# Modulation passes spread over three homes, lag matrices moved on chip, state copies ahead of the router's rows, in a hybrid S5, Fourier and expert layer

**Profiler page.** One profiled execution on the slowest core, in us unless ns is written; L12 is line 12 of the kernel. 1 busy time (PEld: TensorE's weight loads), 2 busy tenths in 40 slices (PEclk: granted clock), 3 DMA queues, 4 the chain that ended last, 5 costly groups with the idle time before them and its releaser, 6 DMA issues.

```text
span 1158.3 us, 32675 instructions
## 1 busy us (share of the span) xinstructions
PE 933.1 (81%) x14126; PEld 553.6 (48%) x14127; DVE 339.1 (29%) x832; ACT 232.7 (20%) x389; POOL 14.8 (1%) x15
## 2 busy tenths in 40 slices
PE   3896479989999686999596969999966899686863
PEld 1574156545555353555353535555533555353432
DVE  7889332432222121222121212222211122121213
ACT  4456231201111110121010101111101111011111
POOL 2000000100000000000000000000000000000000
PEclk9998779879999998999998989999988999899996
DMA  9704999889999999999999999999999999999996
GB/s 382 294 2 113 396 339 385 364 339 415 426 426 427 426 427 427 426 427 427 425 425 425 426 425 427 426 426 425 427 426 427 426 426 427 426 427 426 426 427 218
DMA packets 41746, 451.94 MB, mean 390 GB/s; under 512 B 4330, under 2 KB 4682, under 8 KB 6170
## 3 DMA queue, kind: packets, MB, share of 16 engines
q1 hardware_dynamic: 40842, 449.89, 93.5%
q10 hardware_dynamic: 880, 1.71, 0.7%
HBM read 449.05 MB, written 2.52 MB: 390 GB/s over the span
## 4 chain that ended last, share of the span: by engine, by line
PE 46%; DMA 38%; DVE 9%; SPq 4%; issue 2%; ACT 1%; DVEq 0%; ACTq 0%
DMA ring<-in_w_down 33%; PE ps L921 20%; PE ps L952 11%; SPq L501 4%; DMA ring<-in_w_ada 3%; PE ps L853 3%; PE ps L793 2%; PE ps L573 2%; DMA Bt<-in_b 2%; PE ps L585 2%; PE ps L784 1%; DVE acts L1545 1%; DVE upc L1541 1%; DVE actT L1549 1%; DVE upc L1538 1%
## 5 line engine op out<-in xcount | busy, mean ns | idle before, releaser
L921 PE MATMUL ps<-ring,XT 128*32 128x256 f32 x6528 | 400.5, 397 | 75.0 <-DMA ring<-in_w_gate 38.6
L921 PEld LDWEIGHTS ps<-ring,XT 128*32 128x32 f32 x6528 | 216.2, 114 | 225.9 <-DMA ring<-in_w_up 46.2
L952 PE MATMUL ps<-ring,actT 128*32 128x256 f32 x3264 | 193.5, 386 | 34.4 <-DMA ring<-in_w_down 31.6
L952 PEld LDWEIGHTS ps<-ring,actT 128*32 128x32 f32 x3264 | 101.0, 111 | 113.2 <-DMA ring<-in_w_down 36.2
L1536 DVE TENSOR_SCALAR gcl<-ps 128x256 f32<-128x256 f32 x51 | 21.6, 424 | 271.3 <-PE ps L921 271.3
L1538 DVE TENSOR_SCALAR upc<-ps 128x256 f32<-128x256 f32 x51 | 21.6, 424 | 256.5 <-PE ps L921 256.5
L1198 ACT COPY selT<-ps 128x256 f32<-128x256 f32 x51 | 19.0, 372 | 337.1 <-PE ps L573 337.1
L1195 ACT ACT_TABLE_LOAD x51 | 65.4, 1283 | 3.1 <-DVEq L1499 2.3
L1195 ACT ACTIVATE sgm<-gcl 128x256 f32<-128x256 f32 x51 | 21.3, 417 | 209.0 <-DVE gcl L1536 209.0
L897 PE MATMUL ps<-ys,selT 32*128 32x256 f32 x832 | 61.8, 412 | 0.5 <-ACT ys L1200 0.5
L585 PE MATMUL ps<-ring,cs 128*32 128x256 f32 x352 | 32.7, 536 | 35.8 <-DMA ring<-in_w_ada 35.8
(11 more groups left out here) (254 smaller groups left out, 699.3 us busy)
## 6 DMA issues: line engine op xcount, KB each, us to landing
ring<-in_w_gate SPq DMA_DIRECT2D x64, 2048.0 KB, 30.4
ring<-in_w_up SPq DMA_DIRECT2D x64, 2048.0 KB, 35.9
ring<-in_w_down SPq DMA_DIRECT2D x64, 2048.0 KB, 39.6
ring<-in_w_ada SPq DMA_DIRECT2D x11, 2048.0 KB, 11.8
wout<-in_w_out SPq DMA_DIRECT2D x1, 4096.0 KB, 19.3
w<-in_w_in SPq DMA_DIRECT2D x2, 1536.0 KB, 22.2
wglu<-in_w_glu SPq DMA_DIRECT2D x1, 2304.0 KB, 20.0
spare<-in_w_ada SPq DMA_DIRECT2D x1, 2048.0 KB, 25.9
```

Of the source, the lines that this page charges most:

```text
L921: ins = pe.matmul(out[32 * fq:32 * fq + 32, :], XT[:, k % 2, (k // 2) * 32:(k // 2) * 32 + 32], w(i)[:, k % 4, fq * QU:(fq + 1) * QU], sta ...
L952: ins = pe.matmul(pY[32 * dq:32 * dq + 32, :], actT[:, k % 2, (k // 2) * 32:(k // 2) * 32 + 32], w(i)[:, k % 4, dq * QU:(dq + 1) * QU], st ...
```

**Starting point.**

| | us |
|---|---|
| median of three runs (1159.27 to 1164.09) | 1160.73 |
| the profiled execution | 1160.11 |
| its span, first to last instruction | 1158.3 |
| PE busy | 933.1 (81%) |
| DVE busy | 339.1 (29%) |
| ACT busy | 232.7 (20%) |
| bytes moved | 451.94 MB, mean 390 GB/s |
| mean granted TensorE clock | 0.938 of full |

**Computes.**

```python
mod = silu(cond) @ w_ada + b_ada                  # 1024 x 6144: shift1, scale1, gate1, shift2, scale2, gate2
h = rms_norm(x) * (1 + scale1) + shift1
u_s5, u_f = split(h @ w_in, 768)
for d in (forward, backward):                     # 48 groups of 16 channels, 64 complex states each
    s = scan(A, B @ u_s5)                         # over the 128 positions
    y += Re(C @ s)
y = d_skip * u_s5 + y
y_s5 = gelu(y) * sigmoid(gelu(y) @ w_glu)
y_f = blockdiag(w_fnet) applied to Re(fft2(u_f))
x = x + gate1 * (concat(y_s5, y_f) @ w_out)
h2 = rms_norm(x) * (1 + scale2) + shift2
top4 = top_k(h2 @ w_router + b_router, 4)         # of 32 experts
x = x + gate2 * sum_e comb_e * swiglu_e(h2)       # three 1024 x 1024 matrices for each expert
y = rms_norm(x)
```

**Modification.** Five things, in the order in which they run.

- **Modulation halves.** EARLY gives the eight later halves the homes 2, 0, 2, 0, 2, 1, 0, 2 (before 2, 2, 2, 0, 2, 0, 1, 2). SP issues them after the releases of project(1) and uf in new groups. PE runs (2, 0) behind U, (2, 1) and (3, 0) behind loc, (3, 1) behind uf, (4, 0) behind K and the last three behind yf.
- **Lag matrices.** kd_dram goes. Twenty DMAs copy rows of KK to rows of T in SBUF, ten issued by ACT for one group of channels and ten by SP for the other; in each ten, six after KK is complete and four (the lag 0 with the skip) after POOL's addition.
- **State copies.** ACT copies the first chunks' states before Z and between K's banks; the others follow ahead of what the router's rows need.
- **Router's rows.** PE turns the modulation rows behind fin, forms the row logits behind zT and spreads them between glu's second and third bank. ACT's copies for them follow.
- **Second norm and clearing.** ACT scales POOL's product by the norm, POOL adds the shift row into h2, DVE's modulate goes. The four output banks are cleared by ACT (identity by zero) and no longer by eight products on PE.

The diff, cut to its core:

```diff
@@ homes
-        EARLY = (((1, 0), 0), ((1, 1), 1), ((0, 0), 2), ((0, 1), SPARE), ((2, 0), 2), ((2, 1), 2), ((3, 0), 2), ((3, 1), 0),
-                 ((4, 0), 2), ((4, 1), 0), ((5, 0), 1), ((5, 1), 2))
+        EARLY = (((1, 0), 0), ((1, 1), 1), ((0, 0), 2), ((0, 1), SPARE), ((2, 0), 2), ((2, 1), 0), ((3, 0), 2), ((3, 1), 0),
+                 ((4, 0), 2), ((4, 1), 1), ((5, 0), 0), ((5, 1), 2))
@@ new helper
+        def lags(eng, g2, jj, i, n, x, m):
+
+            if n:
+                r0 = 64 * g2
+                eng.dma_start(T[r0 + 16 * jj:r0 + 16 * jj + 16, i:i + n, :, :].rearrange("p i k h -> p (i k h)"),
+                              KK[r0 + 16 * x:r0 + 16 * x + 16, m:m + n, :, :].rearrange("p m k h -> p (m k h)"))\
+                    .then_inc(sem("T_in"), 16)
@@ sync
-            for unit in ((2, 0), (2, 1), (3, 0)):
-                early(unit)
+            early((2, 0))
             sp.wait_ge(bank_full, first["u1"] + 2)
-            for unit in ((3, 1), (4, 0), (4, 1)):
+            for unit in ((2, 1), (3, 0), (3, 1), (4, 0)):
                 early(unit)
             sp.wait_ge(bank_full, first["uf"] + 1)
-            for unit in ((5, 0), (5, 1)):
+            for unit in ((4, 1), (5, 0), (5, 1)):
                 early(unit)
-            sp.wait_ge(bank_full, first["K"] + 4)
+            sp.wait_ge(sem("KK_ready"), 4)
+            for jj in range(CH):
+                lags(sp, 1, jj, 0, jj, 1, 5 - jj)
+                lags(sp, 1, jj, jj + 1, CH - 1 - jj, 0, 1)
+            sp.wait_ge(sem("skip_added"), 2)
+            for jj in range(CH):
+                lags(sp, 1, jj, jj, 1, 2, 0)
             load(wglu[:, :, :].rearrange("p k c -> p (k c)"), w_glu, "wglu_in")
             sp.wait_ge(bank_full, first["yf"] + 1)
             load(brt[:, :], b_router, "route_in")
-            sp.wait_ge(sem("kd_out"), 16 * 6)
+            sp.wait_ge(sem("T_in"), 16 * N_T)
@@ gpsimd, behind the product by the scale row
+                pool.wait_ge(sem("hr_ready"), tau + 1)
+                for b_ in range(2):
+                    h = slice(b_ * HALF, (b_ + 1) * HALF)
+                    natural = lambda a: a.rearrange("p (r kk k) -> p r kk k", kk=2, k=2)
+                    pool.tensor_tensor(h2[:, tau, h].rearrange("p (kk r k) -> p r kk k", kk=2, k=2), natural(h_mid[:, h]),
+                                       natural(rb[:, 1, h]), ALU.add).then_inc(sem("h2_ready"), 1)
@@ tensor: behind U, behind loc, behind uf, behind K, behind yf
+            pe.wait_ge(bank_drained[6], 1)
+            mod_half(2, 0)
...
+            mod_half(2, 1)
+            mod_half(3, 0)
             pe.wait_ge(sem("wfn_in"), 16)
...
+            mod_half(3, 1)
...
+            mod_half(4, 0)
             pe.wait_ge(sem("Zs_ready"), 2)
...
-            for j in range(2, 6):
-                for b_ in range(2):
-                    mod_half(j, b_)
-            pe.wait_ge(sem("T_in"), 16 * 8)
+            mod_half(4, 1)
+            mod_half(5, 0)
+            mod_half(5, 1)
+
+            pe.wait_ge(sem("T_in"), 16 * N_T)
@@ tensor: turn_rows moved behind fin, router's row products behind zT, and in glu's loop
+                if i == 1:
+                    pe.wait_ge(sem("lgr_ready"), 2)
+                    pe.matmul(ps[:, 6, 256:256 + NE + 2], C("ssel", slice(0, 2)), lgr[:, :], start=True, stop=True)\
+                        .then_inc(sem("lgc_full"), 1)
@@ tensor, ahead of the loop
-            for b_ in range(4):
-                pe.wait_ge(bank_drained[b_], uses[b_])
-                ins = pe.matmul(ps[:, b_, :].rearrange("p (a x) -> p a x", x=64), ident[0:32, :],
-                                ident[0:32, 64:128].unsqueeze(1).broadcast_to([32, 8, 64]), start=True, stop=True,
-                                skip_group_check=True)
-            ins.then_inc(sem("out_cleared"), 1)
@@ scalar, before Z and in K's loop
+            lay_states(0)
...
+                if i < 2:
+                    lay_states(4, (i,))
@@ scalar, behind K
-            for g2 in range(2):
-                windows_out(g2, 0, slice(1, 4), slice(4, 7))
-                windows_out(g2, 1, slice(2, 5), slice(0, 3))
+            for jj in range(CH):
+                lags(act, 0, jj, 0, jj, 1, 5 - jj)
+                lags(act, 0, jj, jj + 1, CH - 1 - jj, 0, 1)
             act.wait_ge(sem("skip_added"), 2)
-            for g2 in range(2):
-                windows_out(g2, 2, slice(0, 1), slice(3, 4))
+            for jj in range(CH):
+                lags(act, 0, jj, jj, 1, 2, 0)
             b = filled(act, "yf")
             copy_signal(ycT[:, NCT:KD, :], b.rearrange("p (t x) -> p t x", x=256), "yf", 0, "yf_ready")
-            lay_states(0)
-            act.wait_ge(sem("kd_out"), 16 * 6)
...
-            for t in (4, 8, 12, 16):
-                lay_states(t)
             mod_sum(2)
             mod_sum(3)
-            lay_states(20)
+            lay_states(8)
             mod_sum(4)
...
+            for t in (12, 16, 20):
+                lay_states(t)
             mod_sum(5)
...
             lay_states(24)
...
+            lay_states(28, (0,))
@@ scalar, second norm and clearing
+            def scale_row(tau):
+                act.wait_ge(sem("hg_ready"), tau + 1)
+                act.wait_ge(sem("rs_ready"), tau + 2)
+                act.mul(h_mid[:, :], h_mid[:, :], ss[:, 6 + tau:7 + tau]).then_inc(sem("hr_ready"), 1)
...
+            for b_ in range(4):
+                act.wait_ge(bank_drained[b_], uses[b_])
+                act.mul(ps[:, b_, :].rearrange("p (a x) -> p a x", x=P), C("ident").unsqueeze(1).broadcast_to([P, 4, P]), 0.0)\
+                    .then_inc(sem("out_cleared"), 1)
@@ vector: modulate(0) and modulate(1) go, scales(tau) signals rs_ready
```

More of the change, by code:

```diff
@@ L775, in _ @@
                 full(ins)
+            pe.wait_ge(sem("route_in"), 16 * 2)
+            pe.wait_ge(sem("mT_ready"), 1)
+            for k in range(KD):
+                pe.matmul(ps[0:2, 6, 0:NE], modT2[:, 0, k, :], wrt[:, k, :], start=(k == 0), stop=False, skip_group_check=True)
+            pe.matmul(ps[0:2, 6, 0:NE], C("ones", slice(0, 1))[:, 0:2], brt[:, :], start=False, stop=True,
+                      skip_group_check=True).then_inc(sem("lgr_full"), 1)
             pe.wait_ge(sem("wglu_in"), 16)
@@ L1084, in _, with lay_states @@
             act.sem_inc(sem("ufT_ready"), 1)
+            def lay_states(t, halves=(0, 1)):
+                act.wait_ge(sem("state"), t + 3)
+                for d in halves:
+                    state_rows(act.copy, t, d).then_inc(sem("states_laid"), 1)
+            lay_states(0)
             for s in range(2):
@@ L1091, in _ @@
                             b[:, 0:480].rearrange("p (k m h) -> p k m h", m=5, h=HS), "K", i, "KK_ready")
-            lag = NP * HS
-            def lay_states(t, halves=2):
-                act.wait_ge(sem("state"), t + 3)
-                for d in range(halves):
-                    state_rows(act.copy, t, d).then_inc(sem("states_laid"), 1)
-            def windows_out(g2, x, slots, lags):
-                r0 = 64 * g2 + 16 * x
-                act.dma_start(kd_dram[g2, :, lags.start * lag:lags.stop * lag],
-                              KK[r0:r0 + 16, slots, :, :].rearrange("p m k h -> p (m k h)")).then_inc(sem("kd_out"), 16)
+                if i < 2:
+                    lay_states(4, (i,))
@@ L1150, in _ @@
             copy_signal(fso[:, :, :], filled(act, "fin")[0:G, 0:256].rearrange("g (r x) -> g r x", r=2), "fin", 0, "fso_ready")
+            act.wait_ge(sem("mT_full"), 1)
+            mT = ps[:, 7, :].rearrange("p (j k q r) -> p j k q r", j=2, k=2, q=4)
+            for j in range(2):
+                act.copy(modT2[:, j, :, :].rearrange("p (q k) s -> p k q s", k=2), mT[:, j, :, :, 0:2])\
+                    .then_inc(sem("mT_evac"), 1)
+            act.wait_ge(sem("mT_evac"), 2)
+            act.sem_inc(sem("mT_ready"), 1)
             for kb in range(3):
@@ L1401, in scales @@
                 link(dve.reciprocal(ss[:, 6 + tau:7 + tau], ss[:, 4 + tau:5 + tau]))
+                dve.sem_inc(sem("rs_ready"), 1)
                 tt(rsm[:, tau, :], lgc[:, NE:NE + 2], ss[:, 6 + tau:7 + tau].broadcast_to([P, 2]), ALU.mult)
-            def modulate(tau):
-                dve.wait_ge(sem("hg_ready"), tau + 1)
-                for b_ in range(2):
-                    h = slice(b_ * HALF, (b_ + 1) * HALF)
-                    for kk in range(2):
-                        natural = lambda a: a.rearrange("p (r kk k) -> p r kk k", kk=2, k=2)[:, :, kk, :]
-                        link(dve.scalar_tensor_tensor(out=h2[:, tau, h].rearrange("p (kk r k) -> p kk r k", kk=2, k=2)[:, kk],
-                                                      in0=natural(h_mid[:, h]), scalar=ss[:, 6 + tau:7 + tau],
-                                                      in1=natural(rb[:, 1, h]), op0=ALU.mult, op1=ALU.add))
-                    dve.sem_inc(sem("h2_ready"), 1)
             def logits(tau):
@@ L1427, in _ @@
             scales(0)
```

(1 more changed line is left out.)

49 lines of the change are left out of this document (14 added, 35 removed).

**Predicted.** The expert loop runs at its weights' DMA pace, so idle queue time before it is lost. y's second part 34.7 us earlier, less 0.65 (router's rows), plus 0.5 (tail): 34.6 off 1160.1, 1125.5 profiled, 1126 median; range 1120 to 1137.

**After the run.** Change in run time: -2.3%.

The changed kernel takes 1134.81 us (median of 4, 1134.31 to 1135.16) against 1161.17 for the kernel before on the same chip: a ratio of 0.977, 95% interval 0.9749 to 0.9792. The forecast was 1126.0 with a range of 1120 to 1137. So the sign and the mechanism held, and 26.4 us came where 34.6 had been forecast. The profiled execution took 1134.5 us with a span of 1132.7.

The account below looks back on a forecast made before the run.

Parts of the forecast that it names:

- four signs of being wrong: y's first part released by T after 126; scan starting beyond 84; loop under 420 GB/s; mask later against last logits product.
- the signs of being right: Among them: w_ada loads from 68 to 106, over 250 GB/s; y's second part at 129, released by state copies; loop near 210.
- the forecast's own stretch of 1121 to 1129: The time span, in us, given to the forecast case itself, with chance 0.62.
- rival (a): Later modulation halves still end last, or ACT runs late: 3 to 6 us less gain, 1129 to 1132 us; chance 0.15.
- rival (b): T lands last and decides from 126 on; at 3 us per move, one after another, 1136 us; chance 0.11.
- The delay by (2,0): Modulation pass (2,0), placed ahead of the chunk products, holds them and the scan's start by 0.8 us (ends 0 and 2.6).
- The chunk products end at 81.2: Step on PE ahead of the scan: the chunk products, held 0.8 us by the pass before them, end at 81.2 us.
- An issue takes about 0.45: Issuing one move into T on ACT or SP takes about 0.45 us, ten take 4.5.
- (c): T's moves run in full sequence at 8.5 us each; y's second part 30.7 us later than before, 1191 us; chance 0.05.
- So I count nothing for it: Dropping T's round trip through DRAM was priced at no gain, since the modulation loads had covered it before.
- The tail: Before the loop: clear moved to ACT gains at most 2.1 us, POOL's adds cost DVE 1.4; 0.5 counted as gain.
- The forecast's 2.4: Upper end of what POOL's two adds could cost DVE's logits and mask, in us: the length of both adds.

Follow-up runs that it names:

- the interleaved kernel: The changed kernel with ACT's ten T moves issued between copies of states instead of in a row: 1131.94 us, ratio 0.9761; timed again 1131.37 us, ratio 0.9728.

**Why the forecast came out as it did.**

**What bound the kernel: right.** The queue stood still for want of free homes, and y's second part was bound by late passes; with the passes spread, the copies of the states release it and no load of w_ada does.

**The signs it had named.** Of its four signs of being wrong two came. The scan started beyond 84 (85.21): that is the chunk products below. The mask was later against the logits' last product (204.36 behind 197.78, 6.6 us, where 231.71 behind 226.69 is 5.0); but the forecast's own sum had put 1.4 us of loss there, so this sign did not speak against it. Of the signs of being right, the rate over 250 GB/s from 70 to 110 failed from 80 to 90. The time lies outside the forecast's own stretch of 1121 to 1129, beyond rival (a) and short of the time of rival (b): no case that it priced is what came, and it owes its place in the range to the range's width.

**The delay by (2,0): right, and small.** The pass ran at the full clock, 70.07 to 72.0, and the products started at 71.93 instead of 71.78. The transposes of U were 0.5 us earlier here (68.42 for 68.96), so the delay is 0.7, with 0.8 forecast.

**The chunk products: the step that failed first.** "The chunk products end at 81.2" took their length from a trace in which no load ran beside them, and priced the new loads at nothing. They ended at 84.4, and the run with the loads held shows 3.5 us for it, 2.2 of waits and 1.3 of clock. Everything behind moved: the scan began at 85.21 where 82.0 was forecast, its length (46.0) was as forecast, and KK was complete at 107.5 instead of 104.6.

**ACT's issues: the term that was mis-sized.** "An issue takes about 0.45" came from SP's loads of weights; the on-chip moves took 0.75 each on ACT, 7.5 for ten instead of 4.5. With KK 2.9 late, ACT's last copy ended at 134.6 instead of 128.5, 2.7 behind the scan's last (132.0). The forecast had said that the two were level and that ACT had no slack; its rival (a) held that case, at 1129 to 1132 us, and with both misses the time lies 2 to 3 us beyond it. Taking the row of issues apart gave back 2.5 us by the medians.

**T: the time of landing missed, without effect.** T was in at 122.4, when SP could send the biases, not at 117 to 118, and beyond the later end of 120 too; but the last pass ended at 123.2 and y's first part at 126.2, 8.4 us ahead of the states. Rivals (b) and (c) needed moves one after another, and they ran side by side (medians of 6.1 to 8.5 us from issue to landing, ten issued in 7.5).

**"So I count nothing for it", of the round trip through DRAM: right as a sum, wrong as a reason.** Its cover had been the modulation loads, and the same change takes them away. T by DRAM puts the loop 6.2 us later in the new order (the time 2.9, by one run), and where SP's new wait is missing too, T's late landing takes 10 of the 13 us that the spread had with it (1159.56 and 1149.3 us). The forecast named that wait as a line in a queue and gave it no price.

**The way to the loop: right.** The router's rows cost 0.7 us (glu 3.78 behind y's second part where 3.42 were, and one product of 0.35 in it; 0.65 forecast); up to the output projection it is 0.9, and the last 0.2 were not taken apart. The expert loads started 28.1 us earlier for y's 29.1, and the run with all moves on SP shows no cost of even 7.5 us there. The tail: DVE's two operations beside POOL's adds (2.49 for two) lost 0.76 and 0.85 against the 0.22 of the third of their form, 1.6 where 1.4 was forecast, and that eats what the clear gives. Each of the two started within an add, and the second ended at 201.23, just behind the second add (201.15): they lost what was left of an add, not the whole. By the Trainium skill (SBUF — State Buffer, Who interferes with whom), a DVE instruction with two SBUF inputs and a GpSimd instruction that reads SBUF exclude each other, and the later one waits until the first is over. The trace agrees: 1.6 us were lost beside adds of 2.49. The forecast's 2.4 was the most that this rule could cost, and its own rows already fitted the rule, against its remark that they don't decide it: the second stretched step of the scan ended at 100.49, the skip adds at 100.27. The run without this part finds no difference in time.

**The loop: not settled.** The forecast moved it unchanged. By the profiled pair it is 3.6 us longer, which is within the scatter of 4 us among profiles (2.2 between two profiles of the interleaved kernel, 915.1 and 917.3); whether a part of that is real is open.

**What to carry to other kernels.**

A stage of many short products is also a consumer of DMA: when loads are moved beside it, take its length from a stretch with loads, or let the price of late instructions stand in the sum, and that of the clock if the engine idles. Count the issues of a row of small DMAs on a compute engine as that engine's time, at the price of the same kind of move, and put its own work between them. And when work that covered a transfer is taken away, look for every large load that was held back by that work: here one wait for the transfer was worth 10 us, and the spread without it 3. And where two profiles of one kernel differ by as much as the step that is to be explained, take both, and the median of many runs.
